# Sliding-window scores: the second product of each head reads 64 rows instead of 128

### What is the reference?

```python
def swa_prompt(q, k, v, sinks):
    ...
    s = jnp.einsum('bcqhgd,bckhd->bchgqk', qc, kb).astype(jnp.float32) * SCALE
    s = jnp.where(valid[None, :, None, None, None, :], s, -jnp.inf)
    sink = sinks.astype(jnp.float32).reshape(SWA_KV_HEADS, SWA_GROUP)[None, None, :, :, None, None]
    p = sink_softmax(s, sink)
    o = jnp.einsum('bchgqk,bckhd->bcqhgd', p.astype(v.dtype), vb)
```

### What was edited?

The second product of each head, with the remainders of the keys, reads only the partitions that hold q hi: rows 0 to 63 for bb = 0 and 64 to 127 for bb = 1. The term q lo * k lo is no longer summed. The first product, the mask products, the order and the number of matmuls are the same.

```diff
--- before.py
+++ after.py
@@ -1705,8 +1705,9 @@
                         for h in range(2):
 
                             hd = 2 * h + bb
+                            r = slice(64 * bb, 64 * bb + 64)
                             pe.matmul(view[:, h, 0:W], sq1[w % 2][:, hd, :], sk1[g][:, k0:k0 + W], start=False, stop=False, skip_group_check=True)
-                            ins = pe.matmul(view[:, h, 0:W], sq1[w % 2][:, hd, :], sk2[g][:, k0:k0 + W], start=False, stop=(h == 1), skip_group_check=True)
+                            ins = pe.matmul(view[:, h, 0:W], sq1[w % 2][r, hd, :], sk2[g][r, k0:k0 + W], start=False, stop=(h == 1), skip_group_check=True)
                     ins.then_inc(sm("s_mm"), 1)
```

### Where does the old version spend its time?

One profiled execution on the slowest core, in us unless ns is written; L12 is line 12 of the kernel. 1 busy time (PEld: TensorE's weight loads), 2 busy tenths in 40 slices (PEclk: granted clock), 3 DMA queues, 4 the chain that ended last, 5 costly groups with the idle time before them and its releaser, 6 DMA issues. The chain is left out here.

```text
span 2985.9 us, 47840 instructions
## 1 busy us (share of the span) xinstructions
PE 2803.9 (94%) x19489; PEld 2679.1 (90%) x19489; DVE 1323.7 (44%) x2393; ACT 965.1 (32%) x1948; POOL 134.0 (4%) x108
## 2 busy tenths in 40 slices
PE   6999778899999999999999987889999999999997
PEld 5999667789999999999989987777989999999997
DVE  3114767725533333333461258676083333333335
ACT  4222556625321112211242246565251122111222
POOL 0000002101000000000010000111010000000000
PEclk8999889999999999999999999999999999999998
DMA  8110330032211111121311114102221111111121
GB/s 297 43 58 26 123 113 2 18 123 74 91 63 51 56 56 56 42 70 56 112 68 58 47 59 147 53 1 74 87 87 57 43 42 46 53 42 42 42 86 59
DMA packets 135344, 203.31 MB, mean 68 GB/s; under 512 B 8352, under 2 KB 90320, under 8 KB 134672
## 3 DMA queue, kind: packets, MB, share of 16 engines
q1 hardware_dynamic: 135200, 201.27, 19.7%
HBM read 170.45 MB, written 31.00 MB: 67 GB/s over the span
## 5 line engine op out<-in xcount | busy, mean ns | idle before, releaser
L1590 PE MATMUL ps<-hh,wh 128*128 128x352 f32 x2304 | 756.0, 328 | 14.9 <-DVE wl L1107 11.0
L1592 PE MATMUL ps<-hh,wl 128*128 128x352 f32 x2304 | 744.0, 323 | 0.0
L1591 PE MATMUL ps<-hl,wh 128*128 128x352 f32 x2304 | 742.6, 322 | 0.0
L1590 PE MATMUL ps<-uh,wh 128*128 128x352 f32 x1536 | 500.2, 326 | 4.1 <-DVE modn L1542 2.6
L1591 PE MATMUL ps<-ul,wh 128*128 128x352 f32 x1536 | 493.0, 321 | 0.0
L1592 PE MATMUL ps<-uh,wl 128*128 128x352 f32 x1536 | 493.0, 321 | 0.0
L1590 PEld LDWEIGHTS ps<-hh,wh 128*128 128x128 f32 x2304 | 435.5, 189 | 21.1 <-DVE wl L1107 11.0
L1591 PEld LDWEIGHTS ps<-hl,wh 128*128 128x128 f32 x2304 | 436.6, 189 | 1.3
L1592 PEld LDWEIGHTS ps<-hh,wl 128*128 128x128 f32 x2304 | 435.5, 189 | 0.0
L620 ACT ACTIVATE wh<-raw 128x2048 fp32r<-128x2048 f32 (+1 forms) x90 | 172.0, 1911 | 579.7 <-PE ps L1977 578.9
L1107 DVE TENSOR_TENSOR wl<-raw,wh 128x2048 fp32r<-128x2048 f32 (+1 forms) x90 | 207.6, 2306 | 310.2 <-ACT wh L620 310.2
(11 more groups left out here) (266 smaller groups left out, 3810.2 us busy)
## 6 DMA issues: line engine op xcount, KB each, us to landing
ada_v<-w_ada SPq DMA_DIRECT2D x32, 1024.0 KB, 7.3
raw<-w_up SPq DMA_DIRECT2D x32, 1024.0 KB, 5.1
raw<-w_down SPq DMA_DIRECT2D x32, 1024.0 KB, 5.0
raw<-w_in SPq DMA_DIRECT2D x16, 1024.0 KB, 5.2
x_kept<-xr SPq DMA_DIRECT2D x6, 1408.0 KB, 9.7
xf<-x_kept SPq DMA_DIRECT2D x2, 4224.0 KB, 12.6
x_kept<-xf SPq DMA_DIRECT2D x6, 1408.0 KB, 5.7
xr<-x_kept SPq DMA_DIRECT2D x2, 4224.0 KB, 13.0
```

Source lines behind the costliest of these rows:

```text
L1590: pe.matmul(out, w_hi, m_hi, start=start and k == 0, stop=False)
L1591: pe.matmul(out, w_hi, m_lo, start=False, stop=False)
L1592: return pe.matmul(out, w_lo, m_hi, start=False, stop=stop and k == nk - 1)
```

### How fast was the old version?

| | |
|---|---|
| time, median of 3 runs (range) | 2986.86 us (2982.41 to 2987.79) |
| the profiled execution: its time, its span | 2987.79 us, 2985.9 us |
| PE busy (matmul), whole span | 2803.9 us, 94% |
| DVE busy, whole span | 1323.7 us, 44% |
| ACT busy, whole span | 965.1 us, 32% |
| mean granted TensorE clock | 0.973 |
| score products L1708, L1709 | 128 matmuls each, 302.6 to 401.9 us and up to 1866 us |
| PE idle before L1704 (first matmul of a scores call) for q lo (DVE L1227), in the two window stages | 16.7 us and 16.6 us |

### What was predicted before the run?

In the window stages, about 101 us each, neither TensorE (75 and 76 us) nor VectorE (84 us) was full; a loop through both and ScalarE was. 256 x 0.14 = 36 us, about 60% kept: 2986.9 + 22 = 3009 us, range 2989 to 3030.

### Did it help?

New time over old: 1.0156, so slower.

| | before | after |
|---|---|---|
| time, median (range) | 2987.14 us (2982.41 to 2987.79) | 3032.7 us (3029.56 to 3040.72) |
| ratio, 95% interval | | 1.0156 [1.0139, 1.0174] |
| profiled execution: mean granted clock | 0.973 | 0.963 |
| first scores call to the first mask matmul of the forgetting scores, layer 1 | 102.9 us | 130.2 us |
| the same, layer 2 | 103.4 us | 130.4 us |

A forecast was written before the change was run, and what follows sets the result against it.

The forecast's parts named there:

- Halving the rows saves no time: Window-stage scores: full-height 256-column matmuls start 0.12 us apart, about what their columns need, so half the rows save no stream time.
- Alternating heights make TensorE pause: Scores calls: full, half, full, half on each bank stops weight load and stream overlapping; 8 changes per call, 256 in all.
- The price of a change, estimated at 0.14 us from products of 32 columns: Existing alternation of 128 and 32 rows shows 0.11 us more per change; with 256 columns 0.14 us, 36 us of TensorE time.
- Of TensorE's extra time 60%, 22 us, reaches the end: Window stages: TensorE idles some 26 us of each, partly in query-remainder waits; about 60% of 36 us, 22 us, lengthens the kernel.
- The clock was taken as unchanged, and as something that could only give: Window stages, granted clock 0.87: only a gain was considered, fewer busy rows raising it, about 2980 us; chance of faster 0.05.
- The way to the other side, that 64-row matmuls drain nothing: Scores calls: 64-row matmuls are issued like full ones, nothing drains, time stays at 2987 us, within 0.2%; chance 0.17.

### Why the direction was right and the size wrong

The change made the kernel 45.6 us slower (2987.14 to 3032.7 us, ratio 1.0156), by two things. Every change between a 128-row and a 64-row score product makes TensorE pause, which doubles a scores call from 1.42 to 2.76 us at full clock; at an unchanged clock that is worth some 20 to 31 us. The pauses also bring the granted clock of the two window stages down from 0.87 to 0.75 and 0.76; that is the rest, some 15 to 26 us. The forecast of 3009 us, at most 3030, had only the first of the two.

**Halving the rows saves no time: right.** Matmuls of 128 rows and of 65 rows both start 0.12 us after one another at 256 columns, and with 65 rows in place of 64 in one of the two banks the kernel took 2989.4 us beside 2989.34 for the kernel before.

**Alternating heights make TensorE pause: right, and the mechanism is shown.** The starts are 0.31 us apart instead of 0.12, the weight load no longer ahead of the matmul. The same products, in the kernel with 64 rows but grouped so that a call has two changes of height instead of eight, took 2988.07 us, no time more than before; with four changes 3003.75 us. So it is the change that costs, not the 64-row product. With 65 rows it is gone. The Trainium skill, "TensorEngine Tiling (Array Packing)", Key Properties, has the rule, that a change of tiling mode drains TensorE; these runs agree and put its price here at up to 0.19 us at full clock.

**The price of a change, estimated at 0.14 us from products of 32 columns: too low.** It is 0.19 us at full clock (0.31 - 0.12) and 0.30 us at half clock (0.51 - 0.21). Only the first change of each bank costs less, 0.09 us at full clock. So the eight changes make a full-clock call longer by 1.34 us, 0.17 each, and the 32 calls by up to 43 us of TensorE time, not the forecast's 36.

**Of TensorE's extra time 60%, 22 us, reaches the end: not refuted.** In the kernel before, calls made just as long, 2.76 us, by matmuls with zero weights cost 17.5 us (3006.84 us against 2989.34), 41% of the 43. In another pair, the kernels before and after the change both with zero-weight matmuls added in TensorE's waits, the change cost 19.7 us, 46%. But in both comparisons the longer calls came with a higher clock than the shorter ones (0.91 and 0.97 against 0.87; 0.94 and 0.92 against 0.90), which hides a part of the cost, so these are lower figures. An estimate of the upper one: the two window stages of the changed kernel lasted 130 us at 0.75 and 113 at 0.93, some 1 us for each 0.01 of clock; down to 0.87 that adds some 6 us per layer, so 31 us in place of 19.7. The forecast's 22 us for the pauses lies within 20 to 31, with a price per change that was too low.

**The clock was taken as unchanged, and as something that could only give: the step that failed.** The forecast read the mean of 0.87 and asked only whether fewer rows would raise it. It fell. In the changed kernel half of each window stage runs at 1.2 GHz, with slices of 5 us in which PE is shown busy for all 5.00 us at a granted clock of 0.50. What TensorE did before: its score products started one by one, 0.23 to 0.31 us apart, with waits between the calls. In layer 1 the clock fell some 4 us earlier than in the kernel before, with no long wait ahead of the fall, in layer 2 only after waits of 1.43 and 1.74 us. At that clock everything on TensorE in the stage is slower, not the changed products alone: a scores call takes about 4.6 us (305.73 to 310.32), and its pauses grow as well. That this clock is a cause of the loss is shown by a run that did more work in less time: with 14 blocks of 12 zero-weight matmuls put ahead of waits, and every pause left as it was, the changed kernel took 3000.79 us instead of 3032.7, at a clock of 0.94 and 0.92. The same blocks gave the kernel before some 8 us (2981.11 us beside 2988.68, an interval that reaches down to nothing), and none of it in its window stages. In the window stages alone, of both layers together, the change costs 54.3 us without the blocks and 19.8 with them. Over the whole kernel 45.6 - 19.7 = 26 us goes with the clock; by the ranges of the two kernels with blocks (2998.75 to 3004.02 and 2973.8 to 2992.03) it is known to some 5 us, no better. It is an upper figure, as the blocks took the clock above 0.87; with the estimate above some 15 us are left for the fall below 0.87.

**The way to the other side, that 64-row matmuls drain nothing: refuted** by the 0.31 us.

What stays open: some 7 us of the 54 that the two window stages grew by come back in the stages behind them, whose clock was slightly higher (0.95 against 0.93 in layer 1); no run was made on that. No run held the clock at exactly 0.87 with the pauses in, so how the 45.6 us divide between pauses and clock is known only within the bounds above.

### What carries over to other kernels?

Before cutting the contracted rows of a matmul to 64 or fewer, look at its neighbours: in a row of full-height matmuls each change of height costs a pause, and it saves nothing; group equal heights, or stay above 64 rows. When a change thins out TensorE's work in a stage whose granted clock is already below 1.00, price the clock too: take the stage's work at both clock levels from the trace, because pauses that look like a few tenths of a microsecond can cost nearly as much again through the clock. A control that fills the same length with streaming shows whether the clock has a part; it does not give the exact shares, as the streaming can raise the clock above what it was.

### What did the runs show of the hardware that was not expected?

- A matmul of 65 rows runs among 128-row ones like one of 128 (0.12 us between starts); one of 64 rows does not (0.31 us). The step is sharp.
- Four 64-row products, two on rows 0 to 63 and two on rows 64 to 127, each pair into a bank of its own, took 0.43 us up to the next start, as long as two on one half. This gave back most of what two changes of height cost: the call took 1.46 us, against 1.42 with 128 rows throughout.
- PE busy for all of a 5 us slice does not mean a full clock: 5.00 of 5.00 us busy went with 0.50, and in the kernel before with 0.55 (355 to 360 us).
- The clock can fall with no idle time shown: in one place it went from 1.00 to 0.87 and 0.50 in slices of 1 us, in each of which PE was busy for 1.00 us, while products with pauses ran.
- Zero-weight matmuls in TensorE's waits made the changed kernel 31.9 us faster; the clock of its window stages rose from 0.75 and 0.76 to 0.94 and 0.92.
